# Two weight blocks behind a norm multiplied row by row, first transfers reordered, one norm's spread moved

### What is the reference?

```python
def first_block(x, mem, ...):
    for l in range(DEPTH):                      # DEPTH = 2
        xn = rmsnorm(x, norm_mix[l])
        x = x + (even_mixer if l % 2 == 0 else odd_mixer)(xn, ...)
        x = x + memory_cross_attention(rmsnorm(x, norm_mem_q[l]), rmsnorm(mem, norm_mem_kv[l]), ...)
        h = rmsnorm(x, norm_ffn[l])
        x = x + (swiglu(h, ...) if l % 2 == 0 else moe_swiglu(h, ...))   # 8 experts, top 2
    return rmsnorm(x, norm_final)

def second_block(x, c, ...):
    for l in range(DEPTH):
        mod = (c_act @ ada_w[l] + ada_b[l])[:, None, :]
        sh1, sc1, g1, sh2, sc2, g2 = jnp.split(mod, N_MOD, axis=-1)
        h = rms_norm(x, norm1_w[l]) * (1.0 + sc1) + sh1
        x = x + g1 * hybrid_mixer(h, w_in[l], w_out[l], ...)   # retention + HGRN2
        h = rms_norm(x, norm2_w[l]) * (1.0 + sc2) + sh2
        x = x + g2 * conv_ffn(h, w_gate[l], w_val[l], conv_w[l], conv_b[l], w_down[l])
    return rms_norm(x, final_norm_w)
```

### What was edited?

`two_blocks` multiplies the first two weight blocks behind a norm together: for each block of x, the four matmuls of both weight blocks with x-high, and after all eight blocks of x the two with x-low. It is used for the first projections of the even mixer (`f.q`), the odd mixer (`o.q`) and both hybrid mixers (`b0.hf`, `b1.hf`), and for the first gate and up blocks of the three feed-forward layers, where both accumulate in one bank. The matmuls are the same, in another order. The first transfers are issued in another order: both halves of x, the few constants that the first norm needs, the first two quarters of the first weight unit each with a semaphore of its own, then the columns, the second half of the unit and the rest of the constants. ScalarE loads the table for the root early. Two weight quarters instead of one are split ahead of the first norm's root, and likewise ahead of the first hybrid mixer's norm. The memory norm's spread (`norm_spread(1)`) goes from ahead of `f.u` to between its second and third block. In the first feed-forward layers and the odd mixer some `low` calls leave out the modulation rows, and some move.

```diff
@@ -55,11 +55,12 @@
 _at = 0
-for _name, _n in (("ident", P), ("flip", P), ("before", P), ("ones", P), ("iota", PASSES * CAP), ("tri", NE * NE),
-                  ("chunk_mask", 2 * P), ("eps", 1)):
+for _name, _n in (("ident", P), ("ones", P), ("eps", 1), ("flip", P), ("before", P), ("iota", PASSES * CAP), ("tri", NE * NE),
+                  ("chunk_mask", 2 * P)):
     CONST[_name] = (_at, _n)
     _at += _n
 NCONST = _at
+NFIRST = CONST["flip"][0]
 EARLY = {"causal": (0, 2 * S), "w_s": (512, 512), "b_s": (1024, 512), "pick": (1536, 512)}
@@ -393,9 +397,11 @@
         G.plan("spread0", 1)
-        for k, n in (("f.q", 4), ("f.f", 1), ("f.k", 4), ("line", 1), ("f.S", 4), ("nrm1", 1), ("f.v", 2), ("spread1", 1), ("f.u", 4),
+        for k, n in (("f.q", 4), ("f.f", 1), ("f.k", 4), ("line", 1), ("f.S", 4), ("nrm1", 1), ("f.v", 2), ("f.u", 2), ("spread1", 1), ("f.u2", 2),
                      ("f.vv", 2), ("f.pT", 4), ("f.gm", 4), ("f.pv", 4), ("f.res", 8)):
             G.plan(k, n)
+        for n in range(2):
+            G.at["f.u", 2 + n] = G.at["f.u2", n]
 
@@ -544,9 +550,15 @@
             sp.dma_start(xT[:, 0:4, :], w["xT"][:, 0:4, :]).then_inc(x_in[0], 16)
-            sp.dma_start(const[:, :], w["const"]).then_inc(const_in, 16)
             sp.dma_start(xT[:, 4:8, :], w["xT"][:, 4:8, :]).then_inc(x_in[1], 16)
-            sp.dma_start(cols[:, :], w["cols"]).then_inc(const_in, 16)
+            sp.dma_start(const[:, 0:NFIRST], w["const"][:, 0:NFIRST]).then_inc(const_in, 16)
+            for k in range(2):
+                a = slice(1024 * k, 1024 * (k + 1))
+                sp.dma_start(ring[slot_of(0)][:, a], w["stream"][0, :, a]).then_inc(first_in[k], 16)
+            sp.dma_start(cols[:, :], w["cols"]).then_inc(cols_in, 16)
+            sp.dma_start(ring[slot_of(0)][:, 2048:4096], w["stream"][0, :, 2048:4096]).then_inc(w_full[slot_of(0)], 16)
+            sp.sem_inc(w_full[slot_of(0)], 16)
+            sp.dma_start(const[:, NFIRST:], w["const"][:, NFIRST:]).then_inc(const_late_in, 16)
 
@@ -585,7 +597,6 @@
 
-            load(0)
             sp.dma_start(zs(7), w["w_f"].rearrange("p kb c -> p (kb c)")).then_inc(wf_in, 16)
@@ -656,6 +667,22 @@
 
+            def two_blocks(dsts, ws, x_hi, x_lo, have_hi, have_lo, one_bank=False):
+
+                for kb in range(KB):
+                    a = slice(kb * P, (kb + 1) * P)
+                    have_hi(kb)
+                    for n in range(2):
+                        hi, lo = ws[n]
+                        pe.matmul(dsts[n], hi[:, a], x_hi(kb), start=(kb == 0 and not (one_bank and n)), stop=False,
+                                  skip_group_check=one_bank)
+                        pe.matmul(dsts[n], lo[:, a], x_hi(kb), start=False, stop=False, skip_group_check=one_bank)
+                for kb in range(KB):
+                    have_lo(kb)
+                    done = [pe.matmul(dsts[n], ws[n][0][:, kb * P:(kb + 1) * P], x_lo(kb), start=False, stop=(kb == KB - 1),
+                                      skip_group_check=one_bank) for n in range(2)]
+                return done
+
             ready = lambda kb: None
@@ -665,8 +692,15 @@
 
-            def proj_f(nm, j, key, x_hi=xh, x_lo=xl, have=(ready, ready), order=range(KB), between=None):
-                for m in range(4):
+            def proj_f(nm, j, key, x_hi=xh, x_lo=xl, have=(ready, ready), order=range(KB), between=None, paired=False):
+                if paired:
+                    ws = [weights(nm, j, m) for m in range(2)]
+                    for m in range(2):
+                        G.wait_free(pe, key, 4 * j + m)
+                    done = two_blocks([bank[G.bank(key, 4 * j + m)][:, 0:S] for m in range(2)], ws, x_hi, x_lo, *have)
+                    for m in range(2):
+                        G.filled(done[m], key, 4 * j + m)
+                for m in range(2 if paired else 0, 4):
                     if between:
@@ -792,13 +826,19 @@
                     for f in range(2):
+                        if j == 0 and f == 0:
+                            ws = [weights(f"ffn{i}.gu", 0, g) for g in range(2)]
+                            G.wait_free(pe, key, 0)
+                            done = two_blocks([bank[G.bank(key, 0)][:, g * S:(g + 1) * S] for g in range(2)], ws, xh, xl,
+                                              have_hi, have_lo, one_bank=True)
+                            used(done[0], f"ffn{i}.gu", 0, 0)
+                            G.filled(done[1], key, 0)
+                            continue
                         for g in range(2):
                             hi, lo = weights(f"ffn{i}.gu", j, 2 * f + g)
                             if g == 0:
                                 G.wait_free(pe, key, f)
-                            start = j == 0 and f == 0 and g == 0
-                            mm = block_products(bank[G.bank(key, f)][:, g * S:(g + 1) * S], hi, lo, xh, xl,
-                                                have_hi if start else ready, have_lo if start else ready)
+                            mm = block_products(bank[G.bank(key, f)][:, g * S:(g + 1) * S], hi, lo, xh, xl, ready, ready)
                             used(mm, f"ffn{i}.gu", j, 2 * f + g)
@@ -827,9 +867,9 @@
 
-            pe.wait_ge(const_in, 32)
+            pe.wait_ge(const_in, 16)
             norm(0)
-            proj_f("f.q", 0, "f.q", have=split_ready("f"))
+            proj_f("f.q", 0, "f.q", have=split_ready("f"), paired=True)
             G.wait_free(pe, "f.f")
@@ -838,6 +878,8 @@
             pe.wait_ge(hot_in, 16)
+            pe.wait_ge(cols_in, 16)
+            pe.wait_ge(const_late_in, 16)
             G.wait_free(pe, "line")
@@ -857,8 +899,7 @@
             proj_t("f.v", 0)
-            norm_spread(1)
-            proj_f("f.u", 0, "f.u")
+            proj_f("f.u", 0, "f.u", between=lambda m: norm_spread(1) if m == 2 else None)
             proj_t("f.vv", 0)
@@ -1084,7 +1125,7 @@
                 rq, rk, rv, hq, kk, hi = fm(zs(0)), fm(zs(1)), zs(2), fm(zs(4)), fm(zs(8)), zs(6)
-                proj_f(f"b{l}.hf", 0, f"b{l}.hf", have=split_ready(f"b{l}"))
+                proj_f(f"b{l}.hf", 0, f"b{l}.hf", have=split_ready(f"b{l}"), paired=True)
                 proj_f(f"b{l}.hq", 0, f"b{l}.hq")
@@ -1189,7 +1230,9 @@
                     nm, j, q = quarters[Q]
-                    if q == 0:
+                    if Q < 2:
+                        act.wait_ge(first_in[Q], 16)
+                    elif q == 0 or Q == 2:
                         wait_unit(act, unit_no[nm, j])
@@ -1269,12 +1312,15 @@
 
+            act.wait_ge(x_in[0], 16)
+            link(act, act.activation(early_root, xT[:, 0, 0:1], ACT.Sqrt, scale=0.0, bias=1.0), "ac")
             squares(0)
-            prep(1)
-            act.wait_ge(const_in, 32)
+            prep(2)
+            act.wait_ge(const_in, 16)
             root(0)
             split_x(0)
-            prep(3)
+            prep(2)
+            act.wait_ge(cols_in, 16)
             act.wait_ge(wf_in, 16)
@@ -1688,8 +1734,8 @@
                         .then_inc(sems["smax"], 1)
-                    if h == 0 and after_first:
-                        after_first()
+                    if after:
+                        after(h)
 
@@ -1708,11 +1754,11 @@
             add_squares(0, range(1, 7))
-            low()
-            dve.wait_ge(const_in, 32)
+            low(2)
+            dve.wait_ge(cols_in, 16)
             norm(0)
             x_low("f")
-            low(3)
+            low(2)
             W(dve, "wfh", 0)
@@ -1735,8 +1781,9 @@
             dve.wait_ge(early_in, 16)
+            dve.wait_ge(const_late_in, 16)
             causal = swp(EARLY, "causal").rearrange("p (t k) -> p t k", t=2)
-            row_max(0, lambda h: causal, after_first=lambda: add_squares(1, range(1, 7)))
+            row_max(0, lambda h: causal, after=lambda h: add_squares(1, () if h else range(1, 7)))
             for h in range(H):
@@ -1887,7 +1934,8 @@
                 hidden_low(FB - 1)
-                low(20 if i < 2 else 18)
+                low(16)
+                low(4 if i < 2 else 2, rows=False)
                 for g in range(4):
@@ -1931,17 +1979,17 @@
                 normalise(2, 2, True, final=False, heads=[h])
-                low()
+                low(rows=False)
             for t in range(2):
                 evac("o.v", t, zs(2)[:, t * 512:(t + 1) * 512], 512)
-            row_max(3, bias)
+            row_max(3, bias, after=lambda h: low(h // 2, rows=False))
             for h in range(H):
                 normalise(3, 2, True, final=False, heads=[h])
                 W(dve, "p", 1, h + 1)
                 dve.scalar_tensor_tensor(out=SM[3][1][:, h, :, :], in0=SM[3][1][:, h, :, :], scalar=lam[:, 5:6],
                                          in1=SM[2][1][:, h, :, :], op0=ALU.mult, op1=ALU.add)\
                     .then_inc(sems["pc"], 1)
-                low()
+                low(h // 2)
             low(4)
@@ -2119,12 +2167,14 @@
```

(15 more changed lines are left out.)

### What did one profiled run look like?

The page is one execution under the profiler, slowest core; times in us unless marked ns, Lnnn a source line. Parts: engine busy times, 40 slices in busy tenths (PEclk is TensorE's granted clock), DMA queues, the critical chain, the costliest instruction groups (busy, mean ns, idle before and its releaser), DMA issues.

```text
span 2485.3 us, 39442 instructions
## 1 busy us (share of the span) xinstructions
PE 2387.0 (96%) x14884; PEld 2043.8 (82%) x14884; DVE 1949.1 (78%) x2671; ACT 1524.2 (61%) x2076; POOL 0.8 (0%) x6
## 2 busy tenths in 40 slices
PE   7999999999999999999999999998899999999998
PEld 6898999899867676777777777775889999899998
DVE  5666778886578898989898989897796787696764
ACT  5555443555377777878787878686644554645552
POOL 0000000000000000000000000000000000000000
PEclk9999999999889999999999999999898999899999
DMA  8343678645569898989898989897233568433440
GB/s 363 136 170 136 271 283 352 242 167 202 203 236 370 314 369 307 368 309 367 310 366 310 366 312 364 312 366 314 103 116 122 204 249 314 151 117 123 183 153 18
DMA packets 87982, 623.67 MB, mean 251 GB/s; under 512 B 9732, under 2 KB 11304, under 8 KB 12968
## 3 DMA queue, kind: packets, MB, share of 16 engines
q1 hardware_dynamic: 87312, 621.28, 65.6%
q10 hardware_dynamic: 536, 0.53, 0.1%
HBM read 620.72 MB, written 1.05 MB: 250 GB/s over the span
## 4 chain that ended last, share of the span: by engine, by line
PE 88%; DVE 7%; ACT 2%; issue 1%; DMA 0%; SPq 0%; ACTq 0%; DVEq 0%
PE bank L634 14%; PE bank L632 14%; PE bank L633 14%; PE bank L656 10%; PE bank L652 10%; PE bank L653 10%; PE bank L812 2%; PE bank L811 2%; PE bank L809 2%; DVE ring_r L1604 2%; PE bank L1066 2%; PE bank L1003 1%; ACT ring_r L1198 1%; PE bank L1014 1%; PE bank L730 1%
## 5 line engine op out<-in xcount | busy, mean ns | idle before, releaser
L1604 DVE TENSOR_TENSOR ring_r<-ring,ring_r 128x1024 fp32r<-128x1024 f32 x402 | 490.2, 1223 | 212.4 <-ACT ring_r L1198 211.7
L1198 ACT ACTIVATE ring_r<-ring 128x1024 fp32r<-128x1024 f32 x402 | 422.9, 1055 | 307.8 <-PE bank L656 146.4
L652 PE MATMUL bank<-XH,ring_r 128*128 128x256 f32 x2112 | 532.7, 289 | 16.7 <-ACT XH L1228 7.4
L653 PE MATMUL bank<-XH,ring_r 128*128 128x256 f32 x2112 | 529.1, 287 | 0.0
L2061 DVE TENSOR_TENSOR ring_r<-ring,Z_r 128x1024 fp32r<-128x1024 f32 x336 | 410.9, 1225 | 50.7 <-ACT Z_r L1464 50.7
L2061 DVE TENSOR_TENSOR ring_r<-ring,mhat_r 128x1024 fp32r<-128x1024 f32 x336 | 407.9, 1220 | 37.0 <-ACT mhat_r L1464 35.4
L652 PEld LDWEIGHTS bank<-XH,ring_r 128*128 128x128 f32 x2112 | 414.0, 196 | 19.7 <-issue 10.2
L1464 ACT ACTIVATE mhat_r<-ring 128x1024 fp32r<-128x1024 f32 x336 | 355.9, 1061 | 109.1 <-PE bank L634 107.3
L1464 ACT ACTIVATE Z_r<-ring 128x1024 fp32r<-128x1024 f32 x336 | 356.2, 1061 | 104.3 <-PE bank L634 104.3
L653 PEld LDWEIGHTS bank<-XH,ring_r 128*128 128x128 f32 x2112 | 414.4, 196 | 0.1
L633 PE MATMUL bank<-ring_r,xn_r 128*96 128x512 f32 x896 | 352.3, 393 | 0.0
(11 more groups left out here) (313 smaller groups left out, 3478.4 us busy)
## 6 DMA issues: line engine op xcount, KB each, us to landing
ring<-in_experts SPq DMA_DIRECT2D x336, 1024.0 KB, 6.8
ring<-in_stream SPq DMA_DIRECT2D x246, 1024.0 KB, 7.1
ring<-in_stream SPq DMA_DIRECT2D x6, 512.0 KB, 5.3
xT<-in_xT SPq DMA_DIRECT2D x2, 512.0 KB, 5.4
mhat<-in_memT SPq DMA_DIRECT2D x1, 1024.0 KB, 16.7
swap<-in_early SPq DMA_DIRECT2D x1, 1024.0 KB, 18.7
swap<-in_late SPq DMA_DIRECT2D x1, 1024.0 KB, 10.2
out_T<-xn SPq DMA_DIRECT2D x8, 128.0 KB, 2.0
```

The costliest lines, as they stand in the source:

```text
L652: pe.matmul(dst, hi[:, a], x_hi(kb), start=(n == 0), stop=False)
L653: pe.matmul(dst, lo[:, a], x_hi(kb), start=False, stop=False)
L1198: act.activation(wh(Q), raw(Q), ACT.Copy).then_inc(sems["whi"], 1)
L1604: dve.tensor_tensor(raw(Q, ring_r), raw(Q), wh(Q).bitcast(F32), ALU.subtract).then_inc(sems["wlo"], 1)
```

### How fast was the old version?

| | |
|---|---|
| median of 3 runs | 2484.06 us (2482.34 to 2484.91) |
| profiled execution | 2487.09 us, span 2485.3 us |
| TensorE matmul busy | 2387.0 us, 96% |
| TensorE weight loads busy | 2043.8 us, 82% |
| VectorE busy | 1949.1 us, 78% |
| ScalarE busy | 1524.2 us, 61% |
| mean granted TensorE clock | 0.973 |

### Did it help?

New time over old: 0.9964, so close to no change.

| | before | after |
|---|---|---|
| median | 2483.95 us (8 runs, 2479.32 to 2488.09) | 2475.11 us (8 runs, 2472.05 to 2476.35) |
| profiled execution | 2487.09 us, span 2485.3 us | 2474.91 us, span 2473.1 us |
| ratio to before | | 0.9964 (0.9954 to 0.9975) |

The kernel is 8.8 us faster, about half of the 16.5 us that were forecast, and the median lies 1.1 us above the range. The spans of the two profiled executions differ by 12.2 us, but the profiled execution of before was 3.1 us above its median of 8 runs, so the traces show where time went and the medians how much.

What follows compares the result with a forecast made beforehand. TensorE, busy 96% of the span, was taken as the bound. Start 5, memory norm 4.5, feed-forward layers 3, hybrid mixers 3 and 2, odd mixer 0.5 made 18 us, less 1.5 for VectorE: 2467.5 us, range 2461 to 2474.

Steps and rivals of the forecast that it cites:

- the 5 us counted for the start: Before the first projection: first matmul about 4 us sooner, another 1 us from the second block's low half being ready early.
- The step that failed: Whole kernel: a microsecond TensorE stops waiting comes off the end, unless VectorE or ScalarE sets the stretch behind.
- The memory norm: Spread ahead of f.u: 3.01 us reciprocal wait and 1.7 us lost at clock 0.79; about 4.5 us come off.
- The pairs: x-low matmuls: 3 us in three feed-forward layers, 3 in last hybrid mixer, 2 in first, 0.5 in odd mixer.
- The 0.96 us that the prediction set against 2.07: First feed-forward layer: eight x-low matmuls take 2.07 us against 0.96 unhindered, about 1 us gained per layer.
- The term of 8.5 us: The pairs' gains together: feed-forward layers 3 us, last hybrid mixer 3, first hybrid mixer 2, odd mixer 0.5.
- 1.5 us for stretches that VectorE bounds: Stretches behind the saved waits: 1.5 us taken off the summed gain of 18 us because VectorE bounds them.
- the rows only change places: Modulation rows on VectorE: they only change places; no gain or loss of their own counted.

### Why was the prediction half right?

The kernel was forecast at 2467.5 us and took 2475.11. About 8 of the 8.8 us gained come from two parts, the memory norm's spread placed behind independent work and the paired weight blocks; the 5 us counted for the start did not reach the end. "Lead" below is how much earlier a matmul starts than the same one, counted from the first, in the kernel before.

**The start.** The prediction counted 5 us: the first weights split sooner, the root's table loaded early, the second block's low half ready. That came true where it was looked for: the first weight matmul started at 14.63 us instead of 19.19, and at the third block TensorE led by 5.5 us. The step that failed is that these 5 us come off the end. The prediction let a saved wait reach the end unless VectorE or ScalarE sets the stretch behind it; what set it here was a transfer. At 46.61 us TensorE had stood 3.51 us for the one-hot table of the relative positions, and it came out of the wait at half clock, which cost another 1.7 us; of the lead 0.3 us was left. In the kernel before this small transfer was issued at 21.2 us and landed 24.4 us later, at 45.6, and TensorE wanted it only at 48.55, so it had 2.9 us of slack, which no list of waits shows. In the changed kernel it was again issued behind several 1 MB transfers, landed at 46.5 and was wanted at about 43.1. Three runs confirm it: with the whole start put back the kernel took 2474.46 us, as good as the changed kernel's 2475.11; with the one-hot table alone issued earlier it took 2466.35; and with the table issued earlier under the old start it took 2473.88. The lost start is the main cause of the shortfall.

The prediction looked at what TensorE waited for and not at what had just arrived in time. From 38 to 46 us the transfers run at 417 GB/s and keep the DMA engines busy all the time (a share of 1.00), and the table landed 0.9 us later than before although TensorE came 5.5 us earlier: a transfer that stands late in a full queue does not come sooner because its reader does. The Trainium skill says in "DMA: Bandwidth & Descriptors", section "Queues, rings and completion order", that on each of the chip's DMA engines descriptors are consumed in ring order. By that rule the descriptors of a late transfer are taken up only behind those ahead of them on the same ring, and the trace agrees: 25.6 us from issue to landing when the table was issued behind the weight units, 14.6 us when it was issued ahead of most of them.

**The memory norm.** The prediction took 4.5 us from the wait of 3.01 us for the reciprocal and from the clock of 0.79 behind it. That was right in mechanism and size: with the spread put back alone the kernel took 2479.64 us, 4.5 us more than the changed kernel (4.0 us by the ratios to the kernel before), with the 3.01 us and the 0.79 back in its trace. It is the largest single part of the 8.8 us that were measured.

**The pairs.** The prediction counted 3 us in the three feed-forward layers, 3 and 2 us in the hybrid mixers and 0.5 us in the odd one, for multiplying the first two weight blocks behind a norm together. The mechanism was right: in the last hybrid mixer VectorE takes 3.25 us for eight blocks of x-low, and their eight matmuls took 3.35 us; with the second block's work in the gap, sixteen take 2.08 us. (The 0.96 us that the prediction set against 2.07 is eight times the distance of two matmuls; a whole unhindered group of eight takes 1.12 us, which leaves the same 1 us.) The term of 8.5 us was too large. With the pairs undone everywhere but in the first projection the kernel took 2478.9 us, so they are worth 3.8 us by the medians (3.2 us by the ratios, 5.8 us by the spans of the two profiled executions). Setting these two traces side by side shows which part was mis-sized. The last hybrid mixer is worth 3.1 us and the three feed-forward layers 1.45, 0.5 and 0.9 us, as counted. The first hybrid mixer is worth 0.5 us and not 2: of the 1.65 us of lead gained there, 1.15 came without the pair. And in the odd mixer, counted at 0.5 us, the changed kernel fell 1.8 us back against the one without pairs. Most of that lies in its last stretch, where the same instructions ran at a mean clock of 0.72 instead of 0.86. So where the clock falls weighs as much as a pair does. The first feed-forward layer shows it too: with the pair and a mean clock of 0.91 over the 20 us from 230 to 250 the lead grew by 0.95 us, and with the same pair but the old start, at a clock of 0.83, it shrank by 0.2 us. What decides between the two clocks is not shown.

**VectorE behind, and the modulation rows.** The prediction took off 1.5 us for stretches that VectorE bounds and said that the rows only change places. The net is right: with the low halves and the rows at the ends of the feed-forward layers and in the odd mixer in their old places the kernel took 2473.51 us, no different. But the rows don't change places freely. TensorE's lead rose to 9.0 us as the wait of 2.4 us for a low half went, and fell to 4.9 us as the postponed rows held up VectorE's convolution. The 1.5 us themselves were not measured.

**The sum.** Start 0, memory norm 4.5, pairs 3.8, moved low halves 0: 8.3 us, against 8.8 measured. By the ratios it is 4.0 and 3.2, and each ratio is known to 2 to 3 us only, so the sum agrees better than its terms are known. The two low halves split ahead of the first hybrid mixer's norm were not tested alone. The direction was right; the start, and to a lesser part the pairs, put the time outside the range.

### What carries over to other kernels?

Ahead of counting an earlier start as a gain, list the transfers that the stretch behind it needs and when each landed: one that landed 3 us ahead of its use lets at most 3 us through, and a late place in a full queue can turn the rest into a wait and a clock drop. In this kernel a small table that a stage needs was best issued ahead of the megabytes that are needed later. A TensorE wait in front of independent work was worth its own length plus the slow clock behind it, 4.5 us for a wait of 3.01, and moving the work ahead of it takes a line or two. Where VectorE was full for tens of microseconds, low halves moved forward for TensorE came back as a later wait.

### What was not expected of the hardware?

A wait of 3.51 us of TensorE was followed by matmul groups of 1.22 us where the same group takes 0.59 us at full clock, so the wait cost 5.2 us in all. The Trainium skill says in "TensorE: Matmul & The Clock Gate", section "Part 1: The HAM clock gate", that the lower clock is the default and activity releases it; the trace agrees, with a mean of 0.79 over the 8 us from 46 to 54 and 1.00 in the same stretch when the wait was taken away.

The clock also moves the spans of profiled executions about: in the expert layers, where no instruction was changed, the lead fell from 4.9 to 3.3 us and came back to 4.8. At the fall the changed kernel's mean clock was 0.83 from 940 to 960 us, against 0.91 in the kernel before at the same work; at the return it was 1.00 from 1065 to 1085 us, against 0.91. Single spans should not be used for terms of a microsecond.
